# Products of probabilities and values issued alternately for two array halves, with a second output bank

**Profile.** The page is one execution under the profiler, slowest core; times in us unless marked ns, Lnnn a source line. Parts: engine busy times, 40 slices in busy tenths (PEclk is TensorE's granted clock), DMA queues, the critical chain, the costliest instruction groups (busy, mean ns, idle before and its releaser), DMA issues.

```text
span 2748.6 us, 56016 instructions; the slowest of 8 cores (2738.2 to 2748.6 us)
## 1 busy us (share of the span) xinstructions
PE 2668.8 (97%) x21072; PEld 1958.4 (71%) x21072; DVE 1474.6 (54%) x2324; ACT 774.8 (28%) x1766; POOL 571.3 (21%) x611
## 2 busy tenths in 40 slices
PE   6999999999999999999989999999999999999997
PEld 4666687668668767866866667876776786687666
DVE  1465558654454455355764554765535535544558
ACT  3655215320221122022256441342102202201212
POOL 3444214200100000010274441330011000001004
PEclk9999999999999999999999999999999999999999
DMA  9643654535534543543885336374344354345442
GB/s 162 117 63 47 116 116 62 108 63 84 85 66 69 98 75 56 94 77 63 137 212 104 61 55 147 70 138 73 64 88 77 61 91 79 64 77 93 73 75 124
DMA packets 72104, 246.31 MB, mean 90 GB/s; under 512 B 7458, under 2 KB 23970, under 8 KB 66850
## 3 DMA queue, kind: packets, MB, share of 16 engines
q0 software_dynamic: 50832, 199.95, 44.1%
q1 hardware_dynamic: 21012, 42.77, 4.8%
HBM read 425.85 MB, written 16.78 MB: 161 GB/s over the span
## 4 chain that ended last, share of the span: by engine, by line
PE 85%; issue 4%; DVE 3%; DMA 3%; ACT 2%; POOL 1%; DVEq 0%; SPq 0%; ACTq 0%; POOLq 0%
PE ps L463 45%; PE ps L618 16%; PE ps L471 14%; PE ps L586 5%; PE ps L608 2%; ACT arena L633 1%; DMA arena<-w_down 1%; POOL arena L1088 1%; DVE arena L1015 1%; PE ps L496 1%; DMA arena<-x 1%; DMA arena<-sinks 1%; DVE arena L875 1%; PE ps L483 1%; PE ps L507 1%
## 5 line engine op out<-in xcount | busy, mean ns | idle before, releaser
L463 PE MATMUL ps<-arena 128*128 128x342 bf16 x8448 | 1229.0, 307 | 0.2
L463 PEld LDWEIGHTS ps<-arena 128*128 128x128 bf16 x8448 | 816.1, 97 | 409.8 <-issue 0.6
L702 ACT ACTIVATE arena<-ps 128x342 f32<-128x342 f32 x528 | 238.0, 454 | 1196.7 <-PE ps L463 1196.7
L618 PE MATMUL ps<-arena 128*128 128x256 bf16 x4928 | 543.6, 273 | 9.5 <-DMA arena<-w_down 5.4
L618 PEld LDWEIGHTS ps<-arena 128*128 128x128 bf16 x4928 | 482.1, 98 | 70.6 <-issue 13.9
L471 PE MATMUL ps<-arena 128*128 128x384 bf16 (+4 forms) x3168 | 484.2, 312 | 30.9 <-DMA arena<-x 21.2
L471 PEld LDWEIGHTS ps<-arena 128*128 128x128 bf16 x3168 | 305.5, 99 | 194.1 <-issue 52.2
L988 DVE TENSOR_SCALAR arena<-arena 128x1024 f32<-128x1024 f32 x176 | 140.0, 795 | 520.4 <-ACT arena L702 519.2
L1043 POOL DMA_DIRECT2D arena<-w_up x176 | 113.5, 647 | 863.8 <-PE ps L463 648.7
L1015 DVE TENSOR_TENSOR arena<-arena,ps 128x256 f32<-128x256 f32 x384 | 156.9, 415 | 194.0 <-PE ps L618 179.9
L586 PE MATMUL ps<-arena 128*128 128x256 bf16 (+1 forms) x2176 | 242.8, 274 | 4.3 <-DVE arena L953 2.0
(11 more groups left out here) (83 smaller groups left out, 1430.7 us busy)
## 6 DMA issues: line engine op xcount, KB each, us to landing
arena<-w_up POOLq DMA_DIRECT2D x176, 512.0 KB, 7.3
arena<-w_down POOLq DMA_DIRECT2D x64, 704.0 KB, 7.6
arena<-w_in POOLq DMA_DIRECT2D x68, 512.0 KB, 7.0
arena<-xtm SPq DMA_DIRECT2D x16, 1024.0 KB, 22.2
arena<-w_out POOLq DMA_DIRECT2D x16, 1024.0 KB, 10.5
out<-arena SPq DMA_DIRECT2D x15, 1024.0 KB, 4.3
arena<-ln SPq DMA_DIRECT2D x8, 1024.0 KB, 13.9
arena<-x POOLq DMA_DIRECT2D x16, 384.0 KB, 25.9
```

The source lines that it names most:

```text
L463: ins = pe.matmul(ps[:, b, 0:n], w[:, kc, :], src[:, kc, t0:t0 + n], start=(kc == 0), stop=(kc == KC - 1))
L618: ins = pe.matmul(ps[:, b, 0:NW], hT[cq][:, r * 128:(r + 1) * 128], w[:, cq, :], start=(cq == 0), stop=(cq == CQ - 1))
L702: act.activation(out=ubuf[:, 2 * (ch % 2) + h, t0:t0 + n], in_=ps[:, b, 0:n], func=AF.Copy).then_inc(free[b], 1)
```

**Starting point.**

| | before |
|---|---|
| median of 3 runs | 2750.94 us (2750.65 to 2752.27) |
| profiled execution, time | 2750.09 us |
| profiled execution, span | 2748.6 us (slowest of 8 cores, 2738.2 to 2748.6) |
| PE busy | 2668.8 us, 97% |
| PEld (weight loads) busy | 1958.4 us, 71% |
| DVE busy | 1474.6 us, 54% |
| ACT busy | 774.8 us, 28% |
| POOL busy | 571.3 us, 21% |
| granted TensorE clock | 0.991 to 0.994 of full on all cores |
| chain that ended last | PE 85%, issue 4%, DVE 3%, DMA 3%, ACT 2%, POOL 1% |

**Task.**

```python
qb = q.reshape(b, n, BLOCK, N_KV_HEADS, Q_PER_KV, HEAD_DIM)   # BLOCK 128, 2 KV heads, 8 queries each, HEAD_DIM 64
kb, vb = band(k), band(v)                                     # this block of keys and the one before
scores = jnp.einsum("bnqkgd,bnskd->bnkgqs", qb, kb) * (HEAD_DIM ** -0.5)
scores = jnp.where(valid, scores, NEG_INF)                    # sliding window of 128
probs = jax.nn.softmax(jnp.concatenate([scores, sink], axis=-1), axis=-1)[..., :-1]
attn = jnp.einsum("bnkgqs,bnskd->bnqkgd", probs, vb)          # the product that is changed
conv = gate_b * causal_depthwise_conv(gate_c * h, short_conv_w)
mix = jnp.concatenate([attn, conv], axis=-1)                  # then @ W_out, LayerNorm, FFN, LayerNorm
```

**Modification.** The convolution has three banks instead of four, and the freed bank 3 takes the value product of KV head 1. The four matmuls of a step go out in the order head 0 this block, head 1 this block, head 0 block before, head 1 block before, where it was both of head 0, then both of head 1. Each head's bank is signalled on its own, and ScalarE copies the output in two instructions of 64 partitions each where it was one of 128. Whoever waited for the output waits for both halves.

```diff
-CONV = (0, 1, 2, 3)
-SB, PTB, OB = ((4,), (5,)), (6,), (7,)
+CONV = (0, 1, 2)
+SB, PTB, OB = ((4,), (5,)), (6,), ((7,), (3,))
...
             def weighted(u, s):
                 p, i = STEPS[u][s]
                 nq = queries(i)[1]
-                b = begin((u, "O", s), OB)
+                bs = [begin((u, "O", s, kv), OB[kv]) for kv in range(2)]
                 taken(pe, (u, "PT", s))
                 for kv in range(2):
                     p0 = 64 * kv
+                    pe.matmul(ps[p0:p0 + 64, bs[kv], 0:2 * nq], v[:, i, p0:p0 + 64], pdp[s % 2][:, 0, 2 * nq * kv:2 * nq * (kv + 1)],
+                              start=True, stop=False)
+                for kv in range(2):
+                    p0 = 64 * kv
                     prev = vc[:, p0:p0 + 64] if u and i == 2 else v[:, i - 1, p0:p0 + 64]
-                    pe.matmul(ps[p0:p0 + 64, b, 0:2 * nq], v[:, i, p0:p0 + 64], pdp[s % 2][:, 0, 2 * nq * kv:2 * nq * (kv + 1)],
-                              start=True, stop=False)
-                    ins = pe.matmul(ps[p0:p0 + 64, b, 0:2 * nq], prev, pdp[s % 2][:, 1, 2 * nq * kv:2 * nq * (kv + 1)],
-                                    start=False, stop=True)
-                ins.then_inc(full[b], 1)
+                    pe.matmul(ps[p0:p0 + 64, bs[kv], 0:2 * nq], prev, pdp[s % 2][:, 1, 2 * nq * kv:2 * nq * (kv + 1)],
+                              start=False, stop=True).then_inc(full[bs[kv]], 1)
...
             def attn_out(u, s):
                 p, i = STEPS[u][s]
                 q0, nq = queries(i)
-                b = landed(act, (u, "O", s))
-                act.activation(out=mixT[:, 2 * p:2 * p + 2, q0:q0 + nq], in_=ps[:, b, 0:2 * nq].rearrange("p (a b) -> p a b", a=2),
-                               func=AF.Copy).then_inc(free[b], 1)
+                for kv in range(2):
+                    p0 = 64 * kv
+                    b = landed(act, (u, "O", s, kv))
+                    act.activation(out=mixT[p0:p0 + 64, 2 * p:2 * p + 2, q0:q0 + nq],
+                                   in_=ps[p0:p0 + 64, b, 0:2 * nq].rearrange("p (a b) -> p a b", a=2), func=AF.Copy).then_inc(free[b], 1)
```

More of the change, by code:

```diff
@@ L579, in _ @@
                             for p in range(4):
-                                taken(pe, (u, "O", STEPS[u].index((p, i))))
+                                for kv in range(2):
+                                    taken(pe, (u, "O", STEPS[u].index((p, i)), kv))
                             for t in range(len(BT[u])):
@@ L1174, in _ @@
                 sp.dma_start(out=xp, in_=x_rows[:, :, 0:NW]).then_inc(xp_in.s, xp_in.up(u))
-                landed(sp, (u, "O", len(STEPS[u]) - 1))
+                for kv in range(2):
+                    landed(sp, (u, "O", len(STEPS[u]) - 1, kv))
                 for t in range(len(BT[u])):
```

**Effect.** The kernel needs nearly the same time, 0.2% more.

The changed kernel took 2758.25 us in the median, the kernel before 2751.82 us beside it. The ratio is 1.002 with a 95% interval of 1.0011 to 1.0029, by which the change costs 5.5 us (3.0 to 8.0); the two medians lie 6.4 us apart. Some executions of every kernel take longer with a lower granted clock on one die; on the chip of the first three experiments some of these are 26 us longer at about 0.98, which widens the intervals of the ratios there, and the medians given beside them leave all the longer ones out.

The account below looks back on a forecast made before the run. The prediction took the mixed attention and convolution stage to be bound by TensorE. Next to no gain from the order, at most 2.4 us for the copy and about 1 us for the bank gave likeliest 1 us more: 2752.0 us (2745.0 to 2757.5).

Parts of the forecast that it names:

- Alternating gains next to nothing: Value products in attention and convolution: both heads already run together, a step costs 0.34 us, and alternating leaves two passes.
- The strongest case for a faster kernel: Value products: if head 1's first waits for head 0's second, 8 us saved, about 2743 us; chance of faster 0.13.
- The lost bank costs about 1 us: Convolution on three banks: copies delayed by 0.39 us may come late in a few tighter slots, about 1 us allowed.
- the one read: Convolution slot begun at 204.50: its bank is needed 2.7 us after its copy, so 0.39 us of delay still fits.
- The second copy costs at most 2.4 us, by the scores alone: ScalarE's second copy reaches TensorE only at six unit 0 waits of scores for exponentials, 0.4 us each at most.
- the sum: Whole kernel: second copy and lost bank together cost 0 to 3 us more, likeliest about 1 us.
- no change: Whole kernel: time within 0.2% of the kernel before, chance 0.69, against 0.13 faster and 0.18 slower.

Follow-up runs that it names:

- the first three experiments: Against the kernel before: new order and three convolution banks with one copy, 2749.1 us; only the copy split, 2753.7 us; both with output banks by turns, 2752.3 us.

**Why the prediction was right in two terms and too low in the third.**

- **What happened.** The kernel became 5.5 us slower by the ratio (1.002, interval 1.0011 to 1.0029) because ScalarE copies each attention output in two instructions instead of one. With the copy split and nothing else changed, the attention and convolution stage of unit 0 took 215.3 us where it was 211.8 (the full change: 215.4), and the kernel 4.4 us more; with the order and the lost bank but one copy it took 211.7 us and the kernel 2749.1 against 2749.3 us. The 1 to 2 us that the whole change lost beyond the 4.4 are not explained.

- **"Alternating gains next to nothing": right.** The prediction read from the recorded starts that the two heads run together already. They do: before, the four value products of a step started at 0, 7, 134 and 140 ns, though the program had both of head 0 first: head 1's first product did not wait for head 0's second. In the changed order they start at 0, 3, 133 and 137 ns. The strongest case for a faster kernel, a pass of 0.13 us saved in each step, thus falls; 3 to 4 ns a step are saved. The Trainium skill's page "TensorE: Matmul & The Clock Gate", Part 3, "The mechanism", says that matmuls start and end strictly in program order; these starts differ, and the measurement decides. The same section has weight loads pulled ahead of matmuls in flight where they go to other rows of the array or to the background weight buffer. That loads are pulled ahead the trace shows, though these use the same 128 rows: all four were begun within 34 ns of the first product.

- **"The lost bank costs about 1 us": it cost nothing.** The 1 us was allowed for tighter slots than the one read, which had 2.7 us to spare. With three banks for the convolution no convolution group waited in either unit, and the order and bank together left the kernel's time where it was.

- **"The second copy costs at most 2.4 us, by the scores alone": the step that failed.** The prediction let the copy reach TensorE only where scores wait for the exponentials, six times at 0.4 us each at most. The size of the copy was right (377 ns for 64 partitions against 389 for 128), and so was this way: six scores came later, by 1.81 us in all (one of them by 0.67, more than the 0.4 allowed). A second way was left out, because the value products had shown no wait before. The value products of a step need the output bank that the copy of the step before frees, and that copy stands behind the exponentials. In the tight slots the exponentials also release the scores, so the copies race 0.66 us of scores and transposes, and a product starts no sooner than 0.25 us after the copy. One copy of 0.39 us fitted, two did not: nine value products came 0.17 to 0.29 us later, 1.84 us. Together that is 3.6 us in this stage, beyond the 0 to 3 us of the sum.

- **Why hardly in unit 1.** There three products came late, by 0.02 to 0.08 us, 0.16 us in all on core 0, and the order of the matmuls gave 0.1 us back: the stage took 201.7 us where it was 201.65. The attention steps are 32 instead of 36 on as many convolution groups, so they lie 6.3 us apart in the mean instead of 5.9, and the scores did not wait for exponentials before either.

- **The number, and the chance of "no change".** The forecast was 2752.0 us, within 2745.0 to 2757.5. The measured ratio on the 2750.94 us that it started from gives 2756.4, inside that range, but the sum behind it reached only 3 us, so it lies there because the range was wide, by luck rather than by the mechanism; the median of 2758.25 us lies just above. A time within 0.2% was given as most likely (0.69), and the ratio lies on that bound. The extra copy makes 3.6 to 4 us on an average core; the slowest of eight, which the metric takes, lost about 6. One thing seen in that difference: after the longest wait of scores, 1.9 us where it was 1.2, one core's matmuls ran at half the clock for 3.4 us, which cost it 1.7 us, and that core was the slowest of the profiled execution. In a second trace of the changed kernel the slowest core had no such stretch, so the rest stays open.

- **Where a repair lies.** With the second half copied by VectorE the stage took 211.7 us, with no wait of a value product. The whole did not gain (ratio 1.0025 against the kernel before): VectorE then lost its turn against GpSimd in the output projection of unit 1, which took 3.3 us longer. And as the order has next to nothing to give, there is nothing to win back but the loss.

**What to carry to other kernels.**

Before reordering small matmuls for two parts of the array, read the starts in the trace: if the pair starts within a few ns, as here within 7, they run together already. Count what a second bank asks of the engine that empties it: ScalarE's copy cost nearly the same for 64 partitions as for 128 (377 and 389 ns), so splitting an output over two banks by partitions nearly doubles that work. And for a bank with one buffer the share of the engine's busy time says nothing; compare the time from the event that releases TensorE to the end of the copy, and the 0.25 us that passed here from that end to the next matmul, with the work that TensorE has before it needs the bank.

**What the hardware showed beyond that.**

- **Behind a wait that grew from 1.2 to 1.9 us the clock was halved on some cores.** Windows of the changed kernel's core 2 (length, busy time of PE, PEld, DVE, ACT, POOL with counts, granted clock, DMA share, GB/s), around the scores that started at 215.93 after a wait of 1.87 us:

```profile
210.00:214.00 4.00, 4.00 (x36) 2.13 (x33) 1.70 (x3) 1.92 (x3) 2.00 (x1) 1.00 0.65 122
214.00:217.80 3.80, 1.81 (x21) 1.07 (x21) 2.38 (x7) 2.71 (x12) 1.23 (x2) 1.00 0.01 2
217.80:221.20 3.40, 3.40 (x13) 1.64 (x11) 1.99 (x7) 2.03 (x11) 1.23 (x2) 0.50 0.02 5
221.20:225.00 3.80, 3.80 (x35) 2.12 (x34) 0.86 (x2) 0.70 (x2) 0.26 (x1) 1.00 0.00 0
```

  The granted clock is 0.50 (1.2 of 2.4 GHz) for 3.4 us, with 13 matmuls where the windows before and behind, at 1.00, have 36 in 4.00 us and 35 in 3.80. This happened at this place on 7 of 32 cores in the four traces with the long wait (the changed kernel twice; the old order with the copy split; the new order with the copy split and the output banks taken by turns) and on none of 24 in the three without it (before; the new order with one copy; the second half copied by VectorE).

- **The number of partitions hardly enters ScalarE's time.** 64 partitions of 256 elements took 377 ns, 128 took 389, 64 of 4 elements 167. The Trainium skill's page "VectorE: DVE Perf Modes", section "The TRN2 errata", counts a ScalarE instruction from PSUM as 172 cycles and one for each element of the free dimension, with no term for partitions; 428 cycles at its 1.2 GHz are 357 ns, an estimate from that page. The trace agrees in what the time hangs on, and is some 20 to 30 ns higher.

- **VectorE and GpSimd take turns, not shares.** On one core an instruction of VectorE that took 2.49 us when it began ahead of GpSimd's took 6.60 when it began 0.1 us behind, and GpSimd's took 6.59 us in the first case and 4.52 in the second. The Trainium skill's page "SBUF — State Buffer", section "SBUF: two separate sides", says that the two have one pair of ports in common, held by whoever starts first for the whole instruction, where VectorE's has two inputs in SBUF, as here, and GpSimd's reads SBUF; the trace agrees. With VectorE 0.4 us later the order was the second one on all eight cores, and the stage was 3.3 us longer.
